# Weight stream of a decoder layer on eight cores: loads of one piece (rows of 8 KB, eight on their way) in place of loads of two pieces (rows of 16 KB, four on their way)

## The chip, the cores and the metric

The kernel runs on all 8 cores of one Trainium2 chip, with no exchange between them. The metric is the device time of the slowest core in microseconds. Cores 0 to 3 are one die, cores 4 to 7 the other. Before the change three runs took 534.77 us (median), 534.4 and 535.69 us.

## The reference

One layer of a decoder in float32: 512 rows of 2048 features. Grouped-query attention with a window of 128 rows and a learned sink for each head, then a layer norm, then a SwiGLU feed-forward of 5632 hidden features, then a second layer norm. What is computed, cut to its lines:

```python
q, k, v = split(x @ w_in)                       # 2048 -> 2048 + 256 + 256
p = softmax over the last 128 keys and the sink  # 32 heads, 4 key heads
x = layer_norm(ALPHA * x + (p @ v) @ w_out)
g, u = split(x @ w_gate_up)                     # 2048 -> 2 * 5632
x = layer_norm(ALPHA * x + (silu(g) * u) @ w_down)
```

## The kernel before, in words

Each core takes 64 of the 512 rows and computes the whole layer for them, with the 128 rows ahead of its own (the halo) for keys and values. So every core reads every weight once, some 176 MB, and the weights are the moving operands of its matmuls.

The weights lie in DRAM as one array `w_rows` of 128 rows, in the order in which they are used; a row goes to one partition of SBUF. That order is the list `STREAM` (`weight_stream`, L42): 4 pieces for keys and values, 16 for the queries, 16 for the attention's output, then for each of 11 chunks of hidden features 8 pieces of gate and up and, one chunk late, 4 pieces of the down projection. That makes 164 pieces of 2048 columns, which is 1 MB or 8 KB for each partition. Behind them stand 8 smaller ones, kind "e", the down projection of the last chunk cut by output columns: 2 of 768 KB, 4 of 512 KB and 2 of 256 KB.

`raw` is a ring of 16 slots of one piece each (`RAW`, L93); piece i lies in slot i mod 16. Slot 15 first holds the halo rows (`xh`, L184), until the key and value pieces are done with them.

SyncE (SP) issues all loads, in the order of the stream (L268 to L282): first `head` (the core's own rows and constants, 632 KB) and the halo (1 MB), then the weights. `loads_of` (L64) joins the pieces by twos into loads of 2 MB whose rows of 16 KB fill two neighbouring slots; the "e" pieces are loads of their own. Ahead of each load SP waits for three things:

- `w_used` (L275): the halo's slot is free; this concerns the one load that takes slot 15 for the first time.
- `w_used` (L277): TensorE (PE) is done with the piece that lay in the load's last slot.
- `raw_in` (L280): an earlier load has landed, so that no more than `IN_FLIGHT` (L103), 8 MB, is on its way. `landed_before` (L123) finds which load that is. With loads of 2 MB it is the fourth before.

Each slot has a semaphore `raw_in`; a load counts on that of its first slot. PE walks through the stream (L709 on): for the first piece of a load it waits for the load (L732), does the piece's matmuls (`kv_piece` L582 and L587, `column_piece` L597, `row_piece` L607, `end_piece` L619), and counts `w_used`. Attention, transposes and the activations are done between pieces, on PE, DVE and ACT. After the last piece the second layer norm and the store of 64 rows follow.

The lines of SP's loop that say how much is on its way:

```python
            for n, load in enumerate(LOADS):
                last = load.first + load.count - 1
                ...
                if last >= RAW:
                    sp.wait_ge(w_used, last - RAW + 1)
                if landed_before(n) >= 0:
                    place, count = ARRIVED[landed_before(n)]
                    sp.wait_ge(raw_in[place], count)
```

Of the kernel before, what the change touches and what calls it, by code (L numbers as in the profile page):

```python
# [25 lines left out]
PIECE_COLS = 4 * BANK  # L26
# [9 lines left out]

END_BLOCKS = (2, 1, 2)

Load = namedtuple("Load", "first count")


def weight_stream(ff_chunks):  # L42
    stream = []

    def add(kind, chunk, parts):
        for part in parts:
            stream.append(Piece(kind, chunk, part, PIECE_COLS))

    add("kv", 0, range(4))
    for pair in range(KVH // 2):  # L50
        add("q", pair, range(8))
    for g in range(KVH):
        add("o", g, range(4))
    for c in range(ff_chunks):
        add("gu", c, range(8))
        if c > 0:
            add("d", c - 1, range(4))
    for n, segment in enumerate(SEGMENTS):
        for part in range(4 // END_BLOCKS[n]):
            stream.append(Piece("e", n, part, 2 * END_BLOCKS[n] * segment.width))  # L60
    return stream


def loads_of(stream):  # L64
    loads, i = [], 0
    while i < len(stream):
        count = 1 if stream[i].kind == "e" else 2
        loads.append(Load(i, count))
        i += count
    return loads  # L70


def trunk_rows(nc, head_rows, x_halo, ln2_in, w_rows, ff_chunks, out):
    T = out.shape[0] // 2
    D = 2 * out.shape[1]
# [9 lines left out]
    STREAM = weight_stream(FF_CHUNKS)  # L85
# [5 lines left out]
    SUM_END = [END["e", n] for n in range(len(SEGMENTS))]  # L91
    GU_END = [END["gu", c] for c in range(FF_CHUNKS)]
    RAW = 16  # L93
    LOADS = loads_of(STREAM)
    LOAD_OF = [n for n, load in enumerate(LOADS) for _ in range(load.count)]

    ARRIVED = {}
    uses = [0] * RAW
    for n, load in enumerate(LOADS):
        uses[load.first % RAW] += 16  # L100
        ARRIVED[n] = (load.first % RAW, uses[load.first % RAW])

    IN_FLIGHT = 8 * PIECE_COLS  # L103

# [12 lines left out]
    SPREADS = 4  # L117

    AT = [0]
    for load in LOADS:  # L120
        AT.append(AT[-1] + sum(STREAM[load.first + b].cols for b in range(load.count)))

    def landed_before(n):  # L123

        return min(m for m in range(-1, n) if AT[n + 1] - AT[m + 1] <= IN_FLIGHT)

    def source(n):

        return w_rows[:, AT[n]:AT[n + 1]]

    with ExitStack() as ctx:  # L131
        def sb(name, shape, dt=F32, scope=ctx):
            return scope.enter_context(nc.sbuf_tensor(name, shape, dt))

        def sem(name):
            return ctx.enter_context(nc.semaphore(name))

        raw = sb("raw", [P, RAW, PIECE_COLS])
# [41 lines left out]


        assert KD * HALO == PIECE_COLS
        ring = raw[:, :, :].rearrange("p s c -> p (s c)")
        xh = raw[:, RAW - 1, :].rearrange("p (k t) -> p k t", t=HALO)  # L184


# [13 lines left out]
        raw_in = [sem(f"raw_in{s}") for s in range(RAW)]  # L200
# [4 lines left out]
        w_used = sem("w_used")  # L205
# [61 lines left out]
        @block.sync  # L267
        def _(sp):  # L268
            sp.dma_start(head[:, :], head_rows).then_inc(head_in, 16)  # L269
            sp.dma_start(xh, x_halo).then_inc(xh_in, 16)  # L270
            for n, load in enumerate(LOADS):
                last = load.first + load.count - 1
                if last == RAW - 1:

                    sp.wait_ge(w_used, KV_END + 1)  # L275
                if last >= RAW:
                    sp.wait_ge(w_used, last - RAW + 1)  # L277
                if landed_before(n) >= 0:
                    place, count = ARRIVED[landed_before(n)]
                    sp.wait_ge(raw_in[place], count)  # L280
                at = load.first % RAW * PIECE_COLS
                sp.dma_start(ring[:, at:at + AT[n + 1] - AT[n]], source(n)).then_inc(raw_in[load.first % RAW], 16)  # L282

            for made, n in enumerate((1, 0)):
                sp.wait_ge(out_made, made + 1)
                sp.dma_start(out[:, COLS[n]], y_row[:, COLS[n]]).then_inc(out_sent, 16)
            sp.wait_ge(out_sent, 48)
# [289 lines left out]
        def _(pe):  # L577
            def kv_piece(i, piece):
                slot = raw[:, i % RAW, :]
                for b in range(4):  # L580
                    k = 4 * piece.part + b
                    nc.tensor.matmul(ps[:, KV_HALO, :], xh[:, k, :], slot[:, columns(b)], start=k == 0,  # L582
                                     stop=k == KD - 1)
                for b in range(4):
                    k = 4 * piece.part + b
                    for h in range(2):
                        step = nc.tensor.matmul(ps[half(h), KV_OWN, 0:KV_DIM], xo[:, k, :],  # L587
                                                slot[:, lanes(2 * b + h, KV_DIM)], start=k == 0, stop=k == KD - 1)
                return step
# [52 lines left out]
            def q_transpose(c):  # L642
                pe.wait_ge(q_rows_made, c + 1)
                for j in range(PAIRS):
                    step = nc.tensor.transpose(ps[:, QT_BANK[c], lanes(j, P)], q_rows[:, lanes(j, P)], ident[:, :])
                step.then_inc(q_tr, 1)
# [71 lines left out]
            for i, piece in enumerate(STREAM):  # L718
                if piece.kind == "kv" and piece.part == 0:
                    pe.wait_ge(head_in, 16)  # L720
                    pe.wait_ge(xh_in, 16)
                if piece.kind == "o" and piece.part == 0:
                    pe.wait_ge(o_cols_made, piece.chunk + 1)
                if piece.kind == "gu" and piece.chunk == 0 and piece.part % 4 == 0:
                    pe.wait_ge(x1_made, piece.part // 4 + 1)
                if piece.kind == "gu" and piece.part == 0 and piece.chunk > 1:
                    pe.wait_ge(gu_rows_made, piece.chunk - 1)
                if piece.kind == "d" and piece.part == 0:
                    pe.wait_ge(hm_made, piece.chunk + 1)
                if piece.kind == "e" and piece.chunk == piece.part == 0:  # L730
                    pe.wait_ge(hm_made, FF_CHUNKS)
                if i == LOADS[LOAD_OF[i]].first:  # L732
                    place, count = ARRIVED[LOAD_OF[i]]
                    pe.wait_ge(raw_in[place], count)
                if piece.kind == "kv":
                    step = kv_piece(i, piece)
                elif piece.kind == "q":
                    step = column_piece(i, piece, lambda part, b: xo[:, 2 * part + b, :], Q_BANK[piece.chunk])
                elif piece.kind == "gu":
                    step = column_piece(i, piece, lambda part, b: x1t[:, part, b, :], GU_BANKS[piece.chunk % 2])  # L740
                elif piece.kind == "o":
                    k = PAIRS * piece.chunk + piece.part
                    step = row_piece(i, o_cols[:, k, :], FIRST, k == 0, k == KD - 1)
                elif piece.kind == "d":
                    step = row_piece(i, hm[:, piece.chunk % 2, piece.part, :], SEGMENTS,
                                     piece.chunk == piece.part == 0, False)
                else:
                    step = end_piece(i, piece)
                step.then_inc(w_used, 1)

                if i == KV_END + 1:
                    k_cols()
                for c in range(KVH // 2):
                    if i == Q_END[c] + 1:
                        q_transpose(c)
                    if i == Q_END[c] + 2:
                        scores(2 * c)
                    if i == Q_END[c] + 3:
                        scores(2 * c + 1)
                    if i == Q_END[c] + 4:  # L760
                        transpose_p(2 * c)
                    if i == Q_END[c] + 5:
                        p_times_v(2 * c)
                    if i == Q_END[c] + 6:
                        transpose_p(2 * c + 1)
                    if i == Q_END[c] + 7:
                        p_times_v(2 * c + 1)
                if i == END["o", 0]:
                    residual(lambda k: xo[:, k, :], FIRST)
                if i == O_END:  # L770
                    merge_moments(0)
                    transpose_x1()
                for c in range(FF_CHUNKS):
                    if i == GU_END[c] + 1:
                        h_transpose(c)
                if i == END["d", 0]:
                    residual(x1_cols, SEGMENTS)
# [79 lines left out]
```

## Time and profile before

| | |
|---|---|
| three runs | 534.4, 534.77 (median), 535.69 us |
| the profiled execution | 535.7 us |
| its span, slowest core (core 3) | 533.6 us; all cores 531.0 to 533.6 us |
| PE busy | 400.9 us, 75% |
| weight loads of PE | 149.2 us, 28% |
| DVE, ACT, POOL busy | 35.8, 32.4, 25.7 us |
| read from DRAM | 177.87 MB, 334 GB/s over the span |

The span is the time from the first to the last instruction of the slowest core. What a run counts beyond it, 2.1 us in the profiled execution, lies around it. "DMA share" is the part of the time in which the 16 DMA engines of the core were working on packets; a packet here is one row of a load, or one of the 16 counts on a semaphore that end it. SPq is SP's own queue: DMA issues and waits.

### The profile page before, as it was taken

The numbers are of one execution on the slowest core, as the hardware profiler recorded it, in microseconds if no ns is written. First come the engines' busy times: TensorE is split into PE (matmuls) and PEld (weight loads), VectorE is DVE, ScalarE is ACT, GpSimd is POOL, SyncE is SP. The second block draws the span as 40 slices with busy tenths as digits, with TensorE's granted clock in tenths as the row PEclk, the third lists the DMA queues.
The fourth block names the chain that finished last, engine by engine and source line by source line (L and its number), as shares of the span: only waits on it lengthen the run. The fifth ranks groups of instructions, "written<-read, shape, count | busy, mean of one in ns | idle before, by whom it ended". The sixth has DMA issues, their size and how long they took to land.

```text
span 533.6 us, 4192 instructions; the slowest of 8 cores (531.0 to 533.6 us)
## 1 busy us (share of the span) xinstructions
PE 400.9 (75%) x1824; PEld 149.2 (28%) x1824; DVE 35.8 (7%) x115; ACT 32.4 (6%) x81; POOL 25.7 (5%) x47
## 2 busy tenths in 40 slices
PE   5799999997988685867657667666767677776594
PEld 1343334632322341312212213212212122221141
DVE  2001042303100000000000000000000000000003
ACT  0000031310010000000000000000000000000010
POOL 6830000000000000000000000000000000000000
PEclk9989899997788989898998998989899988898987
DMA  8999999999999999999999999999999999999992
GB/s 238 339 340 345 339 343 345 336 340 349 344 335 348 345 343 346 346 346 346 338 348 344 341 349 346 344 341 346 345 334 343 353 339 351 341 351 344 348 331 103
DMA packets 13705, 178.66 MB, mean 335 GB/s; under 512 B 1524, under 2 KB 1780, under 8 KB 3064
## 3 DMA queue, kind: packets, MB, share of 16 engines
q1 hardware_dynamic: 13536, 178.32, 97.2%
q8 instruction: 14, 0.23, 0.2%
q10 hardware_dynamic: 152, 0.08, 0.1%
q14 instruction: 3, 0.02, 0.0%
HBM read 177.87 MB, written 0.52 MB: 334 GB/s over the span
## 4 chain that ended last, share of the span: by engine, by line
DMA 92%; PE 6%; DVE 1%; issue 0%; SPq 0%; DVEq 0%
DMA raw<-in_w_rows 92%; PE ps L582 4%; PE ps L587 2%; PE ps L619 1%; DVE y_row L553 0%; DVE y_row L542 0%; DVEq L131 0%; PE ps L684 0%; SPq L270 0%; SPq L269 0%; SPq L280 0%; SPq L282 0%; DVE stats L487 0%; DVE meanvar L489 0%; DVE rstd L504 0%
## 5 line engine op out<-in xcount | busy, mean ns | idle before, releaser
L597 PE MATMUL ps<-raw,x1t 128*64 128x512 f32 x704 | 183.0, 668 | 76.6 <-DMA raw<-in_w_rows 75.9
L597 PEld LDWEIGHTS ps<-raw,x1t 128*64 128x64 f32 x704 | 54.3, 151 | 197.9 <-issue 111.4
L607 PE MATMUL ps<-raw,hm 128*64 128x384 f32 (+2 forms) x480 | 81.2, 483 | 33.9 <-DMA raw<-in_w_rows 33.8
L607 PEld LDWEIGHTS ps<-raw,hm 128*64 128x64 f32 x480 | 34.3, 144 | 86.5 <-issue 71.2
L597 PE MATMUL ps<-raw,head 128*64 128x512 f32 x128 | 31.6, 636 | 0.0
L607 PE MATMUL ps<-raw,o_cols 128*64 128x512 f32 x128 | 31.5, 631 | 0.0
L528 DVE TENSOR_TENSOR hm<-sg,ps 128x256 f32<-128x256 f32 x11 | 4.6, 421 | 372.5 <-ACT sg L392 372.5
L385 ACT ACTIVATE gu_rows<-ps 128x512 f32<-128x512 f32 x11 | 6.6, 597 | 320.6 <-PE ps L597 320.6
L325 POOL TENSOR_TENSOR y_row<-y_row,ln 128x384 f32<-128x384 f32 x1 | 1.0, 994 | 497.4 <-ACT y_row L417 497.4
L582 PE MATMUL ps<-raw 128*128 128x512 f32 x32 | 18.9, 747 | 5.9 <-DMA raw<-in_w_rows 5.9
L320 POOL TENSOR_SCALAR bias<-head 64x192 f32<-64x192 f32 x32 | 21.9, 684 | 5.5 <-DMA head<-in_head 2.9
L607 PEld LDWEIGHTS ps<-raw,o_cols 128*64 128x64 f32 x128 | 9.3, 143 | 17.1 <-issue 17.1
L597 PEld LDWEIGHTS ps<-raw,head 128*64 128x64 f32 x128 | 8.9, 143 | 16.5 <-issue 16.3
L582 PEld LDWEIGHTS ps<-raw 128*128 128x128 f32 x32 | 7.2, 237 | 16.7 <-issue 16.7
L710 PE MATMUL ps<-y_row,pick 4*128 4x512 f32 x8 | 7.2, 1072 | 4.1 <-POOL alpha_ident L311 4.1
L619 PE MATMUL ps<-raw,hm 128*64 128x384 f32 (+2 forms) x48 | 8.8, 502 | 1.5 <-DMA raw<-in_w_rows 1.4
L587 PE MATMUL ps<-raw,head 128*64 128x256 f32 x64 | 8.7, 417 | 0.0
L355 ACT ACTIVATE prob<-prob,negm 128x192 f32<-128x192 f32 x16 | 7.1, 443 | 13.6 <-DVE negm L453 13.6
L703 PE MATMUL ps<-ident,gu_rows 128*128 128x128 f32 x44 | 7.8, 303 | 0.0
L392 ACT ACTIVATE sg<-ps 128x256 f32<-128x256 f32 x11 | 4.2, 384 | 48.9 <-PE ps L703 48.9
L656 PE MATMUL ps<-kt,qt 64*128 64x192 f32 x32 | 6.6, 349 | 0.0
L656 PEld LDWEIGHTS ps<-kt,qt 64*128 64x128 f32 x32 | 5.4, 196 | 3.6 <-issue 3.6
(76 smaller groups left out, 111.4 us busy)
## 6 DMA issues: line engine op xcount, KB each, us to landing
raw<-in_w_rows SPq DMA_DIRECT2D x82, 2048.0 KB, 24.4
raw<-in_w_rows SPq DMA_DIRECT2D x4, 512.0 KB, 22.4
raw<-in_w_rows SPq DMA_DIRECT2D x2, 768.0 KB, 21.4
raw<-in_x_halo SPq DMA_DIRECT2D x1, 1024.0 KB, 8.8
head<-in_head SPq DMA_DIRECT2D x1, 632.0 KB, 6.1
raw<-in_w_rows SPq DMA_DIRECT2D x2, 256.0 KB, 22.6
out_rows<-y_row SPq DMA_DIRECT2D x1, 256.0 KB, 2.2
out_rows<-y_row SPq DMA_DIRECT2D x1, 192.0 KB, 2.1
```

The source lines that it names most:

```text
L320: nc.gpsimd.tensor_scalar(bias[half(h), pair, :], dist[half(h), :], -SLOPE[2 * pair + h], None, ALU.mult).then_inc(bias_made, 1)
L355: nc.scalar.activation(prob[:, g % 2, j, :], prob[:, g % 2, j, :], ACT.Exp, bias=negm[:, j:j + 1], accum_out=rsum[:, j:j + 1])
L385: nc.scalar.activation(gu_rows[:, c % 2, :], ps[:, GU_BANKS[c % 2], :], ACT.Copy)\
L528: nc.vector.tensor_tensor(hm[:, c % 2, :, :], sg[:, :, :], ps[:, H_BANKS[c % 2], :].rearrange("p (j s t) -> p j s t", s=2, t=T)[:, :, 1, : ...
L582: nc.tensor.matmul(ps[:, KV_HALO, :], xh[:, k, :], slot[:, columns(b)], start=k == 0, stop=k == KD - 1)
L587: step = nc.tensor.matmul(ps[half(h), KV_OWN, 0:KV_DIM], xo[:, k, :], slot[:, lanes(2 * b + h, KV_DIM)], start=k == 0, stop=k == KD - 1)
L597: step = nc.tensor.matmul(ps[half(h), bank, :], lhs(piece.part, b), slot[:, columns(2 * b + h)], start=first, stop=last)
L607: step = nc.tensor.matmul(ps[half(h), bank, 0:width], lhs, slot[:, cols], start=first, stop=last)
L619: step = nc.tensor.matmul(ps[half(h), bank, 0:width], hm[:, (FF_CHUNKS - 1) % 2, j, :], slot[:, lanes(2 * b + h, width)], start=False, sto ...
L656: step = nc.tensor.matmul(ps[:, ATT_BANKS[g][j // 2], lanes(j % 2, KEYS)], qt[:, g, j, :, :].rearrange("p h t -> p (h t)"), kt[:, g, :], s ...
L703: step = nc.tensor.transpose(ps[:, H_BANKS[c % 2], lanes(j, P)], gu_rows[:, c % 2, lanes(j, P)], ident[:, :])
L710: nc.tensor.matmul(ps[:, SPREAD_BANKS[n % 2], :], pick[:, n // 2, :], ln2_rows[:, columns(n % 2)], start=True, stop=True).then_inc(ln2_spr ...
```

## The change

The loads by twos go, and with them `Load`, `loads_of`, `LOADS`, `LOAD_OF`, `ARRIVED` and the flat view `ring`. Each of the 164 pieces of 1 MB is a load of its own, 8 KB for each partition, into its own slot, and counts on that slot's semaphore. SP's three waits stand ahead of each piece. `IN_FLIGHT` stays at 8 MB, so `landed_before` now finds the eighth piece before. PE waits ahead of each piece. The array in DRAM, its order, the 8 "e" loads and all the arithmetic stay.

```diff
-def loads_of(stream):
-    loads, i = [], 0
-    while i < len(stream):
-        count = 1 if stream[i].kind == "e" else 2
-        loads.append(Load(i, count))
-        i += count
-    return loads
...
+    def arrived(i):
+        return i % RAW, 16 * (i // RAW + 1)
...
-    for load in LOADS:
-        AT.append(AT[-1] + sum(STREAM[load.first + b].cols for b in range(load.count)))
+    for piece in STREAM:
+        AT.append(AT[-1] + piece.cols)
...
-            for n, load in enumerate(LOADS):
-                last = load.first + load.count - 1
-                if last == RAW - 1:
+            for n, piece in enumerate(STREAM):
+                if n == RAW - 1:
 
                     sp.wait_ge(w_used, KV_END + 1)
-                if last >= RAW:
-                    sp.wait_ge(w_used, last - RAW + 1)
+                if n >= RAW:
+                    sp.wait_ge(w_used, n - RAW + 1)
                 if landed_before(n) >= 0:
-                    place, count = ARRIVED[landed_before(n)]
+                    place, count = arrived(landed_before(n))
                     sp.wait_ge(raw_in[place], count)
-                at = load.first % RAW * PIECE_COLS
-                sp.dma_start(ring[:, at:at + AT[n + 1] - AT[n]], source(n)).then_inc(raw_in[load.first % RAW], 16)
+                sp.dma_start(raw[:, n % RAW, 0:piece.cols], source(n)).then_inc(raw_in[n % RAW], 16)
...
-                if i == LOADS[LOAD_OF[i]].first:
-                    place, count = ARRIVED[LOAD_OF[i]]
-                    pe.wait_ge(raw_in[place], count)
+                place, count = arrived(i)
+                pe.wait_ge(raw_in[place], count)
```

## Rows read from the trace of the kernel before

**Rows 1.** The page's part 2: the whole span in 40 equal slices, slowest core.
```profile
DMA  8999999999999999999999999999999999999992
GB/s 238 339 340 345 339 343 345 336 340 349 344 335 348 345 343 346 346 346 346 338 348 344 341 349 346 344 341 346 345 334 343 353 339 351 341 351 344 348 331 103
DMA packets 13705, 178.66 MB, mean 335 GB/s; under 512 B 1524, under 2 KB 1780, under 8 KB 3064
```

**Rows 2.** The page's part 4: shares of the chain that ended last.
```profile
DMA 92%; PE 6%; DVE 1%; issue 0%; SPq 0%; DVEq 0%
```

**Rows 3.** The chain that ended last, in order of time: start us, us, what.
```profile
1.64 15.38 DMA raw<-in_w_rows
...
17.16 6.07 PE ps L582 x8
...
44.30 15.68 DMA raw<-in_w_rows
...
501.00 22.05 DMA raw<-in_w_rows
...
523.09 3.63 PE ps L619 x24
...
530.88 0.27 DVE y_row L553
```

**Rows 4.** The page's part 5: the two costliest groups of PE and their idle time.
```profile
L597 PE MATMUL ps<-raw,x1t 128*64 128x512 f32 x704 | 183.0, 668 | 76.6 <-DMA raw<-in_w_rows 75.9
L607 PE MATMUL ps<-raw,hm 128*64 128x384 f32 (+2 forms) x480 | 81.2, 483 | 33.9 <-DMA raw<-in_w_rows 33.8
```

**Rows 5.** The page's part 6: weight loads, count, KB each, us from issue to landing.
```profile
raw<-in_w_rows SPq DMA_DIRECT2D x82, 2048.0 KB, 24.4
raw<-in_w_rows SPq DMA_DIRECT2D x4, 512.0 KB, 22.4
raw<-in_w_rows SPq DMA_DIRECT2D x2, 768.0 KB, 21.4
raw<-in_w_rows SPq DMA_DIRECT2D x2, 256.0 KB, 22.6
```

**Rows 6.** DMA view, core 3, 100 to 500 us: packets, MB, rate; then q1's.
```profile
DMA packets 9461, 137.71 MB, mean 344 GB/s; under 512 B 1055, under 2 KB 1055, under 8 KB 1055
...
q1 hardware_dynamic: 9449, 137.53, 99.4%
```

**Rows 7.** The same view, 513 to 519 us, cores 0 to 7 in order.
```profile
DMA packets 491, 2.01 MB, mean 335 GB/s; under 512 B 55, under 2 KB 55, under 8 KB 491
...
DMA packets 496, 2.03 MB, mean 338 GB/s; under 512 B 57, under 2 KB 57, under 8 KB 496
...
DMA packets 510, 2.01 MB, mean 335 GB/s; under 512 B 55, under 2 KB 55, under 8 KB 510
...
DMA packets 505, 2.05 MB, mean 341 GB/s; under 512 B 58, under 2 KB 58, under 8 KB 505
...
DMA packets 522, 2.00 MB, mean 334 GB/s; under 512 B 56, under 2 KB 56, under 8 KB 522
...
DMA packets 526, 1.98 MB, mean 330 GB/s; under 512 B 58, under 2 KB 58, under 8 KB 526
...
DMA packets 534, 2.01 MB, mean 336 GB/s; under 512 B 59, under 2 KB 59, under 8 KB 534
...
DMA packets 498, 2.01 MB, mean 335 GB/s; under 512 B 52, under 2 KB 52, under 8 KB 498
```

**Rows 8.** One line's view: SP's load issues, ns min/median/max; whole span, then 501.6 to 502 us.
```profile
L282 SPq DMA_DIRECT2D raw<-in_w_rows x90: 327/328/3229, 1.6 to 503.1; - x90
...
L282 SPq DMA_DIRECT2D raw<-in_w_rows x1: 732/732/732, 501.5 to 501.5; - x1
```

**Rows 9.** Waits of SP's queue: us in total, times, longest.
```profile
SPq L280 <- DMA raw<-in_w_rows: 431.0, 76, 7.2
...
SPq L282 <- PE ps L587: 8.9, 1, 8.9
```

**Rows 10.** Windows, 44 to 48 us: us, busy of PE, PEld, DVE, ACT, POOL, PEclk, DMA share, GB/s.
```profile
44.00:48.00 4.00, 4.00 (x22) 1.51 (x20) 1.22 (x3) 1.08 (x2) 0.00 (x0) 1.00 0.98 348
```

More of the change, by code:

```diff
@@ L37 @@
 END_BLOCKS = (2, 1, 2)
-Load = namedtuple("Load", "first count")
 def weight_stream(ff_chunks):
@@ L93, in trunk_rows @@
     RAW = 16
[L94 to L98, printed above, removed]
-    for n, load in enumerate(LOADS):
-        uses[load.first % RAW] += 16
-        ARRIVED[n] = (load.first % RAW, uses[load.first % RAW])
+    def arrived(i):
+        return i % RAW, 16 * (i // RAW + 1)
     IN_FLIGHT = 8 * PIECE_COLS
@@ L182, in trunk_rows @@
         assert KD * HALO == PIECE_COLS
-        ring = raw[:, :, :].rearrange("p s c -> p (s c)")
         xh = raw[:, RAW - 1, :].rearrange("p (k t) -> p k t", t=HALO)
@@ L270, in _ @@
             sp.dma_start(xh, x_halo).then_inc(xh_in, 16)
-            for n, load in enumerate(LOADS):
-                last = load.first + load.count - 1
-                if last == RAW - 1:
+            for n, piece in enumerate(STREAM):
+                if n == RAW - 1:
                     sp.wait_ge(w_used, KV_END + 1)
-                if last >= RAW:
-                    sp.wait_ge(w_used, last - RAW + 1)
+                if n >= RAW:
+                    sp.wait_ge(w_used, n - RAW + 1)
                 if landed_before(n) >= 0:
-                    place, count = ARRIVED[landed_before(n)]
+                    place, count = arrived(landed_before(n))
                     sp.wait_ge(raw_in[place], count)
-                at = load.first % RAW * PIECE_COLS
-                sp.dma_start(ring[:, at:at + AT[n + 1] - AT[n]], source(n)).then_inc(raw_in[load.first % RAW], 16)
+                sp.dma_start(raw[:, n % RAW, 0:piece.cols], source(n)).then_inc(raw_in[n % RAW], 16)
             for made, n in enumerate((1, 0)):
```

## The prediction

> **What bounds the kernel now.** I read the slices first. From the second slice to the last but one the DMA engines are at nine tenths or more, and the rate stays between 331 and 353 GB/s [rows 1]. Then the chain: 92% of what leads to the end is weight loads in flight [rows 2]. In order of time, the chain is a load, PE's 27 us on keys and values (17.16 to 44.30 us), loads to 523.05 us, and a tail of some 8 us: the last "e" pieces, the layer norm and the store's issue [rows 3]. PE itself waits for weights for 75.9 and 33.8 us in its two largest groups [rows 4], so it isn't what sets the pace. In the middle, 100 to 500 us, the core reads 344 GB/s with 99.4% of the time of its 16 engines spent on packets of the weights' queue [rows 6]. A stream that is always busy ends when its bytes have passed: only the rate, the first bytes or the tail can move the end.
>
> One thing the reader should take from the landing times: a load of 2 MB takes 24.4 us [rows 5], four times what 2.097 MB need at 344 GB/s (6.1 us). It waits behind three others; the engines never wait for it.
>
> **The change part by part.**
>
> *Bytes and order.* Nothing changes: 82 loads of 2 MB [rows 5] become 164 of 1 MB, together 172.0 MB either way, which take 500 us at 344 GB/s. The 8 "e" loads stay as they are.
>
> *Packets.* This is the one edit that touches the busy resource. A load has 128 rows and 16 counts: in the middle 9461 packets carried 137.71 MB, 68.7 for each MB, and 1055 of them are small ones, 16 for each of 66 loads [rows 6]. With rows of 8 KB it is 128 + 16 for each 1.0486 MB, or 137.3 per MB. So 82 x 144 = 11,808 packets are added for the same bytes. The trace has no long stretch of 8 KB rows. The nearest is 513 to 519 us, where, beside the counts, only the "e" rows of 2 to 6 KB pass (on each core every packet is under 8 KB) [rows 7]. There the eight cores moved 16.10 MB in 4082 packets, 253.5 per MB, at a mean of 335.5 GB/s (335, 338, 335, 341, 334, 330, 336, 335), against 344 in the middle. A MB takes 46.5 us of engine time at 344 GB/s (16 / 0.344) and 2.5% more at 335.5, which is 1.18 us; over 184.8 extra packets that is 6.4 ns for a packet. Estimate: 11,808 x 6.4 ns / 16 engines = **4.7 us**. From the best core alone (341 GB/s, 505 packets in 2.05 MB: 0.41 us over 177.6 packets, 2.3 ns) it is 1.7 us; from the worst (330 GB/s, 526 in 1.98 MB: 1.97 us over 197 packets, 10.0 ns) it is 7.4 us. I take the mean over the cores, since all eight stream at once. The bound below is 0, and even a gain: the 353 GB/s of the best slice [rows 1] shows that the same rows can pass 2.6% faster.
>
> *SP.* It issues 82 loads more, 328 ns each in the median [rows 8], 27 us in all. This is hidden: SP stands 431 us in its wait for landings [rows 9]. Eight loads on their way instead of four also mean that the queue holds twice the entries. At the end of the stream, where the small loads bring it to eight and ten, an issue took 732 and 3229 ns [rows 8]. The higher of these is over the 3.05 us that 1 MB lasts. But an issue that is slow because much is queued leaves no engine without work; I count 0, and 732 ns x 172 = 126 us would still fit between the waits. If the cover were gone, the loop would be bound by its issues (rival D).
>
> *What lies behind SP's added waits.* Behind each wait stand only the later loads; the two stores come after the whole stream. The amount on its way swings between 7 and 8 MB instead of 6 and 8 MB. Idle DMA engines could gain from it at most the 0.6% that is left in the middle [rows 6], 3 us; I count 0.
>
> *PE.* It has 82 more waits, for loads that were part of the load before. Behind them stand its own matmuls. Where PE waited once for two pieces it waits twice for one; its 110 us of idle time in the two large groups [rows 4] cover that. The "e" pieces already wait one by one, so the tail after 523 us stays.
>
> *The start.* The first piece lands after 1 MB instead of 2 MB, some 3 us sooner at 344 GB/s, and PE's keys and values start and end sooner. That releases the halo's slot, for which SP waited 8.9 us [rows 9]; and now only piece 15 waits for it, not 14 too. It is worth 0: at 44 to 48 us, around that release, the DMA engines were 98% busy at 348 GB/s [rows 10], fed by what was still on its way.
>
> **The sum:** +4.7 us. The profiled execution took 535.7 us, 2.1 us beyond its span of 533.6 us; it becomes 540.4 us. The median of the three runs is 0.9 us below that execution: 534.8 + 4.7 = **539.5 us**, with the forecast's own range at 536.5 to 542.2 us (1.7 to 7.4 us more).
>
> The Trainium skill, SBUF — State Buffer, The DMA setup-cost knee, speaks against the change more strongly. It says a transfer costs some 2 us besides its bytes and that one large transfer beats several. By that rule an estimate for 82 more loads would be 164 us more, 699 us. The trace doesn't agree for loads that overlap: 2 MB pass every 6.1 us though each load is 24.4 us on its way [rows 5, 6].
>
> **The rivals.**
>
> *A: no change, 534.8 us.* What holds the stream to 344 GB/s lies outside the core's DMA engines; a few ns more on a packet are then taken out of time in which it would have waited anyway. For it: all eight cores keep nearly the same time, and slices of the same rows vary from 334 to 353 GB/s [rows 1], more than the effect. The stretch of short rows would then be slow because it is the stream's end. Against it: that stretch is slower on all eight cores [rows 7], while they were still fully fed. The Trainium skill, HBM Reference, Specifications, says that two cores of a pair share the memory, with about 358 GB/s each. By that rule 344 is 96% of a limit which row length doesn't touch, and the time would stay.
>
> *B: faster, 531.8 us.* Engines that run ahead of the slowest are kept fed by the finer window. The place is SP's L280; it decides if the missing 0.6% in the middle [rows 6] is such idling and packets cost nothing. The price is at most 3 us, which is why I think little of it.
>
> *C: faster, 522.1 us.* Shorter rows let the two cores that share a memory collide less. Should the rate rise to that of the best slice, 353 GB/s [rows 1], 172.0 MB take 487.3 us instead of 500, 12.7 us less. Against it speaks again the stretch of short rows. The Trainium skill, DMA: Bandwidth & Descriptors, section on the iDMA fabric, gives some 702 GB/s for both cores of a pair with loads of 1 MiB in rows of 4 KiB. By that figure each core would have 351 GB/s and lose nothing with short rows; no run here shows it.
>
> *D: much slower, 589 us.* SP's issue becomes the bound, with 3229 ns each: 172 x 3.23 = 556 us in place of the 501.5 us from the first to the last issue [rows 8]. It decides only if the queue runs dry between issues.
>
> **How the numbers follow.** A change under 0.3%, 1.6 us, is about what measuring this kernel can't tell from none. Chances: forecast 0.58, A 0.26, B 0.10, C 0.04, D 0.02. The range 533.5 to 543.0 us holds the forecast with its bounds and A, 0.84; B, C and D lie outside. Its low end gives A 1.3 us of scatter (the three runs spread by that), its high end stands 0.8 us over the worst core's price. Slower: the forecast and D, 0.60. Within 0.3%: A, 0.26. Faster: B and C, 0.14.
>
> **What would show it.** Right: some 25,300 packets on the weights' queue; 340 to 341 GB/s from 100 to 500 us at the same 99% share and 137 packets per MB; 1 MB loads that take about 24.6 us to land (8.39 MB at 341); last landing near 528 us; the same 8 us tail; the first matmul of keys and values some 3 us sooner without the end being so. Wrong: 344 GB/s or more there with the packets doubled (A or C); a share that rises while the rate rises with it (B); or a share under 99%, with SP in its issues and no longer in its wait (D).

## The result and the profile after

The changed kernel takes 543.47 us (median of 5 runs, 542.12 to 544.08) against 535.69 us of the kernel before beside it: ratio 1.0145, interval 1.0128 to 1.0161. That is 7.8 us slower. The way was forecast, the size was not: 4.7 us were expected, and the time stands 0.5 us above the range.

The slices of the changed kernel, on its slowest core, and its packets; they answer to [rows 1]:

```profile
DMA  8999999999999999999999999999999999999992
GB/s 255 337 331 344 334 344 338 330 327 349 342 343 343 340 332 333 320 346 346 343 343 335 340 332 338 342 347 346 333 325 341 331 346 347 338 346 332 330 331 104
DMA packets 25515, 178.68 MB, mean 330 GB/s; under 512 B 2836, under 2 KB 3092, under 8 KB 4376
```

The engines look as busy as before, but the rate runs lower and dips further, to 320 GB/s. The DMA view of 100 to 500 us, which answers to [rows 6]:

```profile
DMA packets 18589, 135.47 MB, mean 339 GB/s; under 512 B 2063, under 2 KB 2063, under 8 KB 2063
...
q1 hardware_dynamic: 18576, 135.28, 98.8%
```

The reader should see two things. There are 137.2 packets for each MB in place of 68.7, and the engines' busy share fell from 99.4% to 98.8%. Over all eight cores the same view gives a mean of 338.8 GB/s and 99.0%, against 344.4 GB/s and 99.4% before. The weights' queue over the whole span, before and after, from part 3 of the two pages (packets, MB, share of 16 engines):

```profile
q1 hardware_dynamic: 13536, 178.32, 97.2%
```
```profile
q1 hardware_dynamic: 25344, 178.33, 96.7%
```

The packets grew by 11,808. On these two cores, the slowest of each run, the busy time of an engine grew from 518.7 us (97.2% of 533.6) to 523.4 us (96.7% of 541.3), by 4.8 us; the rest of the span, in which it did nothing for this queue, grew from 14.9 to 17.9 us, by 2.9 us. The two are different cores (3 before, 7 after), so the mean over all eight is the better measure: there the busy time grew from 517.7 to 523.9 us, by 6.1 us, and the rest from 14.4 to 16.3 us, by 1.8 us.

The chain of waits after, in order of time, which answers to [rows 3]; the loads by size, which answer to [rows 5]; and the waits and issues of SP ([rows 8, 9]):

```profile
1.65 11.88 DMA raw<-in_w_rows
13.66 6.35 PE ps L564 x8
...
508.71 23.50 DMA raw<-in_w_rows
532.25 1.98 PE ps L601 x20
```
```profile
raw<-in_w_rows SPq DMA_DIRECT2D x164, 1024.0 KB, 24.8
```
```profile
SPq L263 <- DMA raw<-in_w_rows: 411.3, 153, 4.4
```
```profile
L264 SPq DMA_DIRECT2D raw<-in_w_rows x172: 327/328/2665, 1.6 to 513.0; - x172
```

PE starts on keys and values at 13.66 us, 3.5 us sooner, and the last load lands at 532.2 us, 9.2 us later. From there to the end of the span it is 9.1 us, and 8.9 to 9.2 us on the other cores. Before, it was 8.9 to 9.3 us on four cores; on the other four PE was still behind with its pieces near the end, among them core 3 with 10.6 us (533.6 less 523.05). SP still waits for landings most of the time, and its issues stayed at 328 ns in the median.

### The profile page after: what moved, and what is told of

The parts are those of the page before. It is cut to its first block, busy times and chain, and to the rows that moved or that the text cites. A ratio compares the mean times of both kernels' runs of the same rounds, so it can differ in the third digit from the quotient of the medians.

```text
span 541.3 us, 4348 instructions; the slowest of 8 cores (538.4 to 541.3 us)
## 1 busy us (share of the span) xinstructions
PE 378.0 (70%) x1824; PEld 133.7 (25%) x1824; DVE 35.5 (7%) x115; ACT 32.3 (6%) x81; POOL 25.7 (5%) x47
## 3 DMA queue, kind: packets, MB, share of 16 engines
q1 hardware_dynamic: 25344, 178.33, 96.7%
## 4 chain that ended last, share of the span: by engine, by line
DMA 89%; PE 9%; DVE 1%; issue 0%; SPq 0%; DVEq 0%
DMA raw<-in_w_rows 89%; PE ps L579 4%; PE ps L564 3%; PE ps L569 1%; PE ps L601 0%; PE ps L638 0%; DVE y_row L535 0%; PE ps L618 0%; DVE y_row L524 0%; PE ps L619 0%; PE ps L627 0%; DVEq L116 0%; SPq L254 0%; PE ps L666 0%; SPq L253 0%
## 5 line engine op out<-in xcount | busy, mean ns | idle before, releaser
L579 PE MATMUL ps<-raw,x1t 128*64 128x512 f32 x704 | 171.1, 608 | 94.3 <-DMA raw<-in_w_rows 93.6
L589 PE MATMUL ps<-raw,hm 128*64 128x384 f32 (+2 forms) x480 | 77.7, 458 | 41.1 <-DMA raw<-in_w_rows 41.0
L579 PEld LDWEIGHTS ps<-raw,x1t 128*64 128x64 f32 x704 | 44.7, 137 | 213.3 <-DMA raw<-in_w_rows 147.8
L589 PEld LDWEIGHTS ps<-raw,hm 128*64 128x64 f32 x480 | 32.3, 136 | 92.8 <-issue 56.3
L579 PE MATMUL ps<-raw,head 128*64 128x512 f32 x128 | 29.4, 599 | 0.0
L564 PE MATMUL ps<-raw 128*128 128x512 f32 x32 | 17.0, 678 | 1.5 <-DMA raw<-in_w_rows 1.5
L579 PEld LDWEIGHTS ps<-raw,head 128*64 128x64 f32 x128 | 8.5, 136 | 15.1 <-issue 14.9
L601 PE MATMUL ps<-raw,hm 128*64 128x384 f32 (+2 forms) x48 | 8.0, 462 | 3.3 <-DMA raw<-in_w_rows 3.1
```

Of the source, the lines that this page charges most:

```text
L579: step = nc.tensor.matmul(ps[half(h), bank, :], lhs(piece.part, b), slot[:, columns(2 * b + h)], start=first, stop=last)
L589: step = nc.tensor.matmul(ps[half(h), bank, 0:width], lhs, slot[:, cols], start=first, stop=last)
L601: step = nc.tensor.matmul(ps[half(h), bank, 0:width], hm[:, (FF_CHUNKS - 1) % 2, j, :], slot[:, lanes(2 * b + h, width)], start=False, sto ...
```

## The experiments

Each kernel ran in five rounds beside the kernel before on the same chip. The added time is the ratio less 1, times the median of that kernel before (535.69 us for the change; 534.15, 537.63, 538.33, 535.42 and 534.25 us in the five groups of experiments). The groups ran on different chips, whose kernel before differs by up to 0.8%, so a difference between two groups is less sure than one within a group. The second column is what was added to the kernel before. The diffs are cut to the lines on which a run turns.

| kernel | rows, loads added | ratio (95%) | added |
|---|---|---|---|
| the change | 10,496 and 82 | 1.0145 (1.0128 to 1.0161) | 7.8 us |
| r8_l2 | 10,496 and 0 | 1.0113 (1.0097 to 1.0130) | 6.0 us |
| r4_l1 | 31,488 and 82 | 1.0383 (1.0367 to 1.0400) | 20.5 us |
| after_12 | 10,496 and 82 | 1.0162 (1.0145 to 1.0179) | 8.7 us |
| r32_l4 | -4,480 and -35 | 0.9998 (0.9989 to 1.0007) | -0.1 us |
| r16_l1 | 0 and 82 | 1.5411 (1.5367 to 1.5456) | 291 us |
| r8_l4 | 10,496 and -36 | 1.0099 (1.0084 to 1.0114) | 5.3 us |
| r4_l2 | 31,488 and 0 | 1.0602 (1.0580 to 1.0624) | 32.4 us |
| r16_l4 | 0 and -36 | 1.0045 (1.0033 to 1.0057) | 2.4 us |
| cut8_l2 | 10,496 and 0 | 1.0078 (1.0060 to 1.0097) | 4.2 us |
| cut8_l4 | 10,496 and -36 | 1.0089 (1.0067 to 1.0111) | 4.8 us |
| tiny | 1,312 of 64 bytes and 82 | 1.0050 (1.0033 to 1.0068) | 2.7 us |
| cut4_l1 | 31,488 and 82 | 1.0340 (1.0319 to 1.0361) | 18.3 us |
| far8_l2 | 10,496 and 0 | 1.0133 (1.0115 to 1.0151) | 7.1 us |
| cut16_l4 | 0 and -36 | 1.0059 (1.0041 to 1.0077) | 3.2 us |
| tiny128 | 10,496 of 64 bytes and 82 | 1.0226 (1.0206 to 1.0246) | 12.1 us |
| tiny2x | 2,624 of 64 bytes and 164 | 1.0117 (1.0098 to 1.0137) | 6.3 us |
| pad16_l2 | 0 and 0 | 1.0002 (0.9993 to 1.0011) | 0.1 us |
| cut8_512 | 10,496 and 0 | 1.0106 (1.0091 to 1.0122) | 5.7 us |

**Rows alone (r8_l2).** The pieces of two loads alternate in DRAM, so that a load of 2 MB takes two rows of 8 KB for each partition.

```diff
+        at = AT[n // 2 * 2]
+        return w_rows[:, at:at + 4 * PIECE_COLS].rearrange("p (b s c) -> p s b c", b=2, s=2)[:, n % 2]
```

> Loads of 2 MB, four on their way, as in the kernel before, but each load in rows of 8 KB (two for each partition), as in the changed kernel. It adds 10,496 rows and no load. Theory R (each row has a price, so that the 7.8 us of the change are those of 10,496 rows and 1,312 counts, 10.6 ns of engine time each): 6.9 us above the kernel before. Theory L (each load has a price, 95 ns on each of 16 engines for 82 more loads): no change, within 1 us. A split of both, as the idle share of the middle hints (it rose from 0.6% to about 1.1% with twice the loads): about 4.5 us above.

6.0 us came, most of the change's 7.8 us without a load added. Theory L falls for the larger part.

**Still shorter rows (r4_l1).** The changed kernel with two rows of 4 KB for each partition, alternating in DRAM in the same way.

```diff
+        return w_rows[:, at:at + 2 * PIECE_COLS].rearrange("p (b s c) -> p s b c", b=2, s=2)[:, n % 2]
```

> Loads of 1 MB, eight on their way, as in the changed kernel, but in rows of 4 KB (two for each partition). It adds 20,992 rows to the changed kernel and no load. Theory R: 13.9 us above the changed kernel, 21.7 us above the kernel before. Theory L: the time of the changed kernel, 7.8 us above the kernel before. The split: about 17 us above the kernel before.

20.5 us came: near theory R (21.7), above the split (17) and far from L (7.8).

**More on its way (after_12).**

```diff
-    IN_FLIGHT = 8 * PIECE_COLS
+    IN_FLIGHT = 12 * PIECE_COLS
```

> The changed kernel with 12 MB on their way instead of 8. Theories R and L: the time of the changed kernel, 7.8 us above the kernel before, within 1 us, and the same idle share of about 1.1% in the middle. Theory W (engines that run ahead go idle at the end of the 8 loads): the idle share falls and the time with it by up to 5 us, to some 3 us above the kernel before.

The window is not the cause: no time came back. In the DMA view of 100 to 500 us the rate and the share are about those of the changed kernel:

```profile
DMA packets 18586, 135.46 MB, mean 339 GB/s; under 512 B 2061, under 2 KB 2061, under 8 KB 2061
...
q1 hardware_dynamic: 18574, 135.28, 99.1%
```

SP's issues did become slow in this kernel, 2.6 us in the median instead of 328 ns:

```profile
L264 SPq DMA_DIRECT2D raw<-in_w_rows x172: 327/2612/8563, 1.6 to 512.2; - x172
```

SP's wait for landings fell to 0.4 us in all. The engines stayed busy all the same (99.2% on the mean of the cores), so slow issues cost nothing while enough loads were queued.

**Longer rows (r32_l4).**

```diff
-        count = 1 if stream[i].kind == "e" else 2
+        count = 1 if stream[i].kind == "e" else 2 if i < 16 or i >= 156 else 4
```

> The other way: from piece 16 to piece 155, loads of four pieces (4 MB) in rows of 32 KB, two on their way; the first 16 and last 8 full pieces by twos as in the kernel before. 35 loads, 4,480 rows and 560 counts fewer than the kernel before. Theories R and L alike: some 3.3 us below the kernel before. If only what is added beyond a point costs (a queue of eight loads, entries), no change. If PE falls behind because it gets four pieces at once, slower by 1 to 5 us.

No change. The same view shows half the packets per MB, 35.7, and hardly a faster stream:

```profile
DMA packets 4935, 138.12 MB, mean 345 GB/s; under 512 B 545, under 2 KB 545, under 8 KB 545
```

So fewer packets brought nothing, in loads of 4 MB. This run changed the rows and the loads together, so it doesn't show by itself that longer rows have no worth; cut16_l4 below bears on that.

**Loads alone (r16_l1), a miss.** Each load becomes two of 64 partitions with rows of 16 KB; SP and PE wait for both.

```diff
+                for part in range(load.count):
+                    mine = lanes(part, P // load.count)
+                    sp.dma_start(ring[mine, at:at + AT[n + 1] - AT[n]],
+                                 source(n)[mine, :]).then_inc((raw_in, low_in)[part][load.first % RAW], 16)
```

> Only the loads are doubled, the rows stay: every load of 2 MB in rows of 16 KB becomes two loads of 64 partitions each, 1 MB, eight on their way, each with a semaphore of its own. It adds 82 loads (1,312 counts) and no row. Theory S (rows and loads have prices of their own that add up; the load's is what the 1 MB loads take beyond the 2 MB loads with 8 KB rows, 1.7 to 2.6 us for 82): 1.7 to 2.6 us above the kernel before. Theory M (something outside caps the stream at about 345 GB/s, so that a small price is hidden as long as rows are long): no change. If loads of 64 partitions don't use the engines evenly: slower by more than 10 us.

The third case came. In the DMA view of 100 to 500 us the engines are always busy, at 216 GB/s:

```profile
DMA packets 6592, 86.37 MB, mean 216 GB/s; under 512 B 1319, under 2 KB 1319, under 8 KB 1319
...
q1 hardware_dynamic: 6582, 86.23, 100.5%
```

It says nothing of the price of a load. The Trainium skill, SBUF — State Buffer, Door 1, says that partitions 0 to 63 reach only 8 of the 16 ports and 64 to 127 the other 8, and that 8 ports carry some 218 GB/s at most. The trace agrees, with 216 to 221 GB/s over the eight cores.

**Loads of 4 MB and rows that alternate (r8_l4, r4_l2, r16_l4).** The same form as r8_l2, with rows of 8, 4 and 16 KB and, in the first and third, loads of four pieces.

```diff
+        at, width = AT[n // 2 * 2], AT[n + 1] - AT[n]
+        return w_rows[:, at:at + 2 * width].rearrange("p (b s c) -> p s b c", s=2, c=RUN)[:, n % 2]
```

> Rows of 8 KB as in the changed kernel, but pieces 16 to 159 in loads of 4 MB, two on their way; 10,496 rows more and 36 loads fewer than the kernel before. Theory S: 6.1 us for the rows, as with loads of 2 MB in rows of 8 KB, less some 1 us for 36 loads: 5.1 us above the kernel before. Theory M: 6.1 us, no less than with loads of 2 MB, if the load's price is not one of each load but of eight loads in the queue.

> Rows of 4 KB in loads of 2 MB, four on their way; 31,488 rows more than the kernel before and no load. Theory S: 20.7 us of the kernel with 1 MB loads and 4 KB rows, less 1.7 to 2.6 us for 82 loads: 18.1 to 19 us above the kernel before. If the load's price is hidden where rows are short: 20.7 us above.

> Rows of 16 KB as in the kernel before, but pieces 16 to 159 in loads of 4 MB, two on their way: 36 loads fewer, no row more or fewer. Theory S: about 1 us below the kernel before. Theory M: no change, as the loads of 4 MB in rows of 32 KB showed none.

r8_l4 (5.3 us) can't be told from r8_l2. r4_l2 took 32.4 us, outside all that was expected, though it has fewer loads than r4_l1; and r16_l4 took 2.4 us with no row added. Both theories left out that where the rows lie in DRAM, or how many of them a partition gets in a load, may have a price too. r8_l2 and r4_l1 aren't clean then, and the cut had to be made without moving anything in DRAM.

**The same reads, cut (cut8_l2, cut8_l4, cut4_l1).** The loads read 16, 32 or 8 KB of DRAM in one go for each partition; only the slots in SBUF (or their halves) are set 32 bytes apart.

```diff
-        raw = sb("raw", [P, RAW, PIECE_COLS])
+        raw = sb("raw", [P, RAW, PIECE_COLS + 8])
...
+                sp.dma_start(raw[:, at:at + load.count, 0:cols],
+                             source(n).rearrange("p (b c) -> p b c", c=cols))
```

> Loads of 2 MB read from DRAM exactly as in the kernel before, in the same order; only the slots in SBUF lie 32 bytes apart, so that each partition's 16 KB are cut into two rows of 8 KB. 10,496 rows more, no load. Theory R (a row has a price, wherever it is read): about the 6.1 us (1.1%) that the 8 KB rows with a gap of 16 KB in DRAM took. Theory O (the order of the reads in DRAM has a price: 16 KB rows with gaps took 0.45% though no row was added): clearly less, 3 us (0.6%) or below.

> As the cut into rows of 8 KB by spaced slots, but pieces 16 to 159 in loads of 4 MB, two on their way, which read 32 KB in one go. 36 loads fewer than with loads of 2 MB, the same rows. If a load has a price of its own: some 1 us below the kernel with loads of 2 MB and the same cut. If only rows have one: the same time.

> The changed kernel, read from DRAM exactly as there, with each partition's 8 KB cut into two rows of 4 KB by spaced halves of the slots. 20,992 rows more than the changed kernel, no load. Theory R: as the 4 KB rows with a gap took, some 20 us (3.8%) above the kernel before. Theory O: nearer the changed kernel's 7.8 us, below 14 us (2.6%).

The cut alone takes 4.2 us, between the two theories; with loads of 4 MB 4.8 us, the same within the intervals. Rows of 4 KB take 18.3 us, 10.5 us beyond the change, though nothing moved in DRAM, so theory O fails as the main cause.

**Added packets that move almost nothing (tiny, tiny128, tiny2x).** Behind each load of weights the kernel before issues a small load into a tile that nobody reads: 16 rows of 64 bytes, or 128 rows, or two loads of 16.

```diff
+                if load.count > 1:
+                    sp.dma_start(tiny[:, lanes(n, 16)], w_rows[0:16, lanes(n, 16)]).then_inc(tiny_in, 16)
```

> The kernel before with 82 small loads more, one behind each load of 2 MB: 16 rows of 64 bytes into a scratch tile, one row and one count for each engine. The loads of weights are untouched. If each load takes some 35 ns of each engine beside its rows and counts: 82 x (35 + 2 x 9) ns = 4.3 us above the kernel before. If only packets have a price, 6 to 10 ns each: 1.0 to 1.6 us. If a load costs nothing: within 0.5 us.

> As the kernel with 82 small loads, but each of 128 rows of 64 bytes: 8 rows and one count for each engine instead of one and one. If the 2.7 us of the small loads are a price of each load: 2.7 us and 574 rows for each engine at 6.4 ns and up, some 6.5 us (1.2%) above the kernel before. If they are 16 ns for each packet: 738 x 16.4 ns = 12 us (2.2%).

> As the kernel with 82 small loads, but with 164, two behind each load of 2 MB. If each load has its price: 5.4 us (1.0%) above the kernel before. If only the first between two loads of weights costs: 2.7 us.

All three go with the packets. tiny adds 2,624 packets (16 rows and 16 counts for each of 82 loads): 2.7 us x 16 engines / 2,624 = 16 ns. tiny2x: 6.3 us over 5,248, 19 ns. tiny128 has 82 loads as tiny has, but 11,808 packets, and takes 12.1 us: 16 ns again, as its second case said; a price of the load would have given 6.5 us. tiny128 adds exactly as many packets as the change does, while its rows of weights stay at 16 KB. Its DMA view of 100 to 500 us:

```profile
DMA packets 18472, 135.38 MB, mean 338 GB/s; under 512 B 10240, under 2 KB 10240, under 8 KB 10240
...
q1 hardware_dynamic: 18459, 135.19, 98.8%
```

Beside that of the changed kernel: 136.4 packets per MB and 137.2, 338 GB/s and 339. The busy share of these two cores, the slowest of each, is 98.8% in both; on the mean of the eight cores it is 98.6% in tiny128 and 99.0% in the changed kernel. tiny128's 12.1 us are more than the change's 7.8, in part because its small rows carry 0.67 MB of their own, some 2 us at 344 GB/s.

**Short reads without more loads (far8_l2), and long ones cut (cut16_l4).** In far8_l2 the two rows of a partition lie in two regions of DRAM. cut16_l4 is cut8_l4 with its slots spaced by twos.

```diff
+        far = w_rows[:, 0:2 * FAR].rearrange("p (b c) -> p b c", b=2)
+        return far[:, :, n * PIECE_COLS:(n + 1) * PIECE_COLS]
```

> Loads of 2 MB in rows of 8 KB, but the two rows of a partition lie in two regions of DRAM some 674 KB apart, so that an engine reads 8 KB in one go and then jumps, as in the changed kernel. 10,496 rows more, no load. Theory O (the rest of the change's price, beyond the 0.78% of the cut, is that of shorter reads in one go): 1.5% above the kernel before, as the whole change. Theory L (the rest is that of 82 more loads): 0.8%, as the cut alone, 4.2 us.

> Loads of 4 MB, two on their way, as in the kernel with rows of 32 KB, read in the same order, but cut into rows of 16 KB by slots spaced in pairs. 36 loads fewer than the kernel before, the same rows. Theory O: the time of the kernel before or below, and not the 0.45% that the same loads took when their 16 KB lay 16 KB apart in DRAM. If a load has its price at any size: 1.2 us (0.2%) below.

far8_l2 comes to 7.1 us: with reads of 8 KB in one go, as the change has them, 10,496 rows alone take nearly all of its 7.8 us. cut16_l4 is 3.2 us slower than the kernel before, where none or a gain was expected. Beside r32_l4, which reads the same loads of 4 MB in rows of 32 KB (-0.1 us), it is 3.3 us slower.

**Controls (pad16_l2, cut8_512).** pad16_l2 has the spacing of cut16_l4 with loads of two pieces, hence no cut; cut8_512 has the cut of cut8_l2 with 512 bytes of spacing. The first two lines are against cut16_l4, the others against cut8_l2.

```diff
-        count = 1 if stream[i].kind == "e" else 2 if i < 16 or i >= 160 else 4
+        count = 1 if stream[i].kind == "e" else 2
...
-        raw = sb("raw", [P, RAW, PIECE_COLS + 8])
+        raw = sb("raw", [P, RAW, PIECE_COLS + 128])
```

> A control for the kernels whose slots are spaced: the kernel before with the same loads, rows and reads, but each pair of slots 32 bytes further on, so that the rows land at other places in SBUF. No packet more. If the spacing is harmless, the time of the kernel before, within 0.15%, and the 0.78% of the cut into 8 KB rows is the rows' own. If it is what cost 0.59% in the kernel with 4 MB loads cut into 16 KB, 0.4% to 0.6% above.

> The cut into rows of 8 KB by spaced slots, with slots 512 bytes apart in place of 32. 10,496 rows more than the kernel before, no load, the same reads. If the spacing is harmless: 0.78% above the kernel before, as with 32 bytes. If where the rows land matters: less, down to none.

The spacing by itself, 32 bytes between pairs of slots, costs nothing (0.9993 to 1.0011), so it is cutting the rows that costs: 4.2 us in one form, 5.7 us in the other. The cut adds rows, and it also gives a partition two rows in one load, where the kernel before and the changed one have one. No run separates these two.

## Why the prediction was right in its way and wrong in its size

*The bound.* Right. The bytes and their order stayed, and the end moved with the stream's rate.

*The packets, +4.7 us: the step that failed, by its size.* The mechanism holds: rows without loads took 4.2 to 7.1 us (cut8_l2, cut8_512, r8_l2, far8_l2), and as many packets of 64 bytes gave the same rate in the middle (tiny128). The loads by themselves can't be the larger part, since 82 small loads took 2.7 us with all their packets (tiny). The price of 6.4 ns for a packet, taken from [rows 7], was too low: 7.8 us x 16 / 11,808 is 10.6 ns, above even the worst core's 10.0.

Packets as dense as in [rows 7] didn't have that low price elsewhere. r4_l1 and cut4_l1 have 259 packets for each MB from 100 to 500 us, against 253.5 there. Their 32,800 added packets took 20.5 and 18.3 us, which is 10.0 and 8.9 ns for each. The view of cut4_l1:

```profile
DMA packets 34201, 131.98 MB, mean 330 GB/s; under 512 B 2014, under 2 KB 2014, under 8 KB 34188
...
q1 hardware_dynamic: 34188, 131.79, 99.5%
```

So 6 us at the end of the stream, where the cores ran from 330 to 341 GB/s, gave a price that long stretches don't confirm. Why that stretch passed faster isn't shown. One difference is that its engines had no idle time: the weights' queue shows 98.5 to 102.2% there, 100.3% on the mean of the cores. On core 3 in the kernel before, 513 to 519 us:

```profile
q1 hardware_dynamic: 505, 2.05, 100.1%
```

In the middle the change lowered the share from 99.4% to 99.0%. But idle time is not all that was missed: over the span, on the mean of the cores, it grew by 1.8 us, and the busy time alone by 6.1 us, which is 1.4 us more than the 4.7. Nor does idle time follow the number of packets: tiny128 has a share of 98.6%, and cut4_l1, with nearly twice the packets of the change, 99.5%. What makes an engine idle between packets isn't shown.

Of the price of 10,496 rows without loads, 4.2 to 5.7 us come with the cut alone; 7.1 us come when each cut is also a jump in DRAM, as it is in the change. All these kernels have two rows for each partition in a load, so some of it may be the price of that. The 0.7 us from there to 7.8 us is left for the 1,312 counts, for which 16 ns from the small loads would give 1.3 us; the intervals are too wide to say more.

*SP's issues, 0; PE's waits, 0; the start, 0; the finer window, 0.* Right. The issues stayed at 328 ns, PE's earlier start moved nothing, and after_12 shows the window to be worth nothing. The tail stayed as it was on four cores (8.9 to 9.3 us before, 8.9 to 9.1 after); on the other four PE no longer ended behind the stream.

*The rivals.* A (a cap outside) falls for rows of 8 KB, but not wholly: r32_l4 gained nothing from fewer packets. C falls: the rate sank. B falls with after_12. D falls with the issues, and after_12, where an issue took 2.6 us, came nowhere near its 589 us.

*The rules of the Trainium skill that the prediction weighed.* Neither 699 us (a fixed 2 us for each load) nor an unmoved time (the shared memory's limit) came. Leaving r4_l2 aside, these runs show 6 to 11 ns of engine time for each added packet of the kernels with rows of 4 or 8 KB, and 16 to 19 ns for an added packet of the small loads, its bytes included. The Trainium skill, DMA: Bandwidth & Descriptors, Why small descriptors are slow, names a fixed overhead for each packet, of about 3 cycles, and weighs it for descriptors of 256 bytes. No run shows whether that is what costs 6 to 11 ns here.

*Open.* The loads of 4 MB: in rows of 16 KB they cost 2.4 and 3.2 us (r16_l4, cut16_l4), in rows of 32 KB nothing, against loads of 2 MB in rows of 16 KB. If loads of 4 MB cost some 3 us in all, the 4,480 fewer rows of r32_l4 would have earned it back, at some 12 ns for each; but in rows of 8 KB loads of 4 MB cost nothing beside those of 2 MB (5.3 against 6.0 us, 4.8 against 4.2). No single price fits all of these. Of r4_l2's 32.4 us a part lies at the end: on all eight cores the chain's last load ends 17.6 to 24.5 us before the span does (9 us in r4_l1), and PE's matmuls follow it in the chain. On its slowest core:

```profile
520.00 27.46 DMA raw<-in_w_rows
...
547.50 5.36 PE ps L612 x24
552.85 6.91 PE ps L624 x48
```

Why PE ends so far behind there, and what the rest is, isn't settled. No kernel tried was faster than the one before.

## What to carry to other kernels

In a kernel whose DMA engines never rest, the number of packets is a term of the sum, also with rows of 8 KB: multiply the packets added by some 10 ns of engine time and divide by 16. Take the price from a stretch of hundreds of us, or from a run that adds packets and nothing else: 6 us at the end of a stream gave 2.3 to 10.0 ns from core to core, and their mean was too low. Rows of 32 KB, tried only in loads of 4 MB, brought nothing here, so try before counting on the gain of going the other way.

## What the runs showed that had not been expected

In these three kernels PE's granted clock went with the size of the loads, which no step of the prediction had touched. The medians of the two dies, from the view of the cores, for the kernel before, the changed one and r32_l4:

```profile
die 0 (median of its cores): 532.3 us, clock 0.917
die 1 (median of its cores): 531.8 us, clock 0.923
```
```profile
die 0 (median of its cores): 540.0 us, clock 0.989
die 1 (median of its cores): 540.5 us, clock 0.985
```
```profile
die 0 (median of its cores): 529.8 us, clock 0.832
die 1 (median of its cores): 531.1 us, clock 0.835
```

With loads of 1 MB PE was granted its full level of 2.4 GHz nearly all the time, with loads of 4 MB clearly less. What PE did differs in its waits for weights (us in total, times, longest):

```profile
PE ps L597 <- DMA raw<-in_w_rows: 75.9, 39, 3.1
```
```profile
PE ps L579 <- DMA raw<-in_w_rows: 88.6, 77, 2.1
```
```profile
PE ps L597 <- DMA raw<-in_w_rows: 46.6, 20, 4.9
```

Small loads give many short waits, large ones few long ones, up to 4.9 us. That the waits set the clock isn't shown, and size alone doesn't: r16_l1, with loads of 1 MB at 216 GB/s, has medians of 0.805 and 0.791. The low clock cost nothing that the time shows, as PE is not the bound: the kernel with the lowest clock of the three is as fast as the one before.

The other surprise is r4_l2. Four rows of 4 KB for each partition, 8 KB apart in DRAM, cost 32.4 us, where two of them in loads of half the size cost 20.5 us.
